# The second expert table's ring of row slots gets eight, the first table's six

### Which function is being tuned?

```python
def peer_ffn(h, w_q, sub_keys, u_tab, v_tab):
    def block(xb):                                    # 128 tokens
        q = (xb @ w_q).reshape(T, PEER_HEADS, 2, PEER_QDIM // 2)
        s = jnp.einsum('thpd,hpkd->thpk', q, sub_keys)
        s_top, i_top = lax.top_k(s, PEER_TOPK)
        ...
        best, pos = lax.top_k(cand.reshape(T, PEER_HEADS, PEER_TOPK * PEER_TOPK), PEER_TOPK)
        experts = jnp.take_along_axis(cand_idx..., pos, axis=-1)
        gate = jax.nn.softmax(best, axis=-1)
        act = jax.nn.gelu(jnp.einsum('thkd,td->thk', u_tab[experts], xb))
        w = (gate * act).astype(xb.dtype)
        return jnp.einsum('thk,thkd->td', w, v_tab[experts])
```

### Which lines change?

The sizes of the two rings change places. The arena keeps its length; the border between the two rings moves by two slots. Since six does not divide the sixteen experts of a head, a u slot is now taken from the running number of the row (`n`), as the v slots already were, on POOL and on DVE. The order in which rows are issued and used is as before.

```diff
-UR, VR = 8, 6
+UR, VR = 6, 8
...
                         if n >= UR:
                             pool.wait_ge(*S.at(layer, "g_ud", n - UR + 1))
                         column = (g % PH) * TOPK + k
-                        pool.indirect_dma_start(uring[:, k % UR, :], None, a["peer_u"],
-                                                bass.IndirectOffsetOnAxis(ap=idx[:, column:column + 1], axis=0)).then_inc(s_u[k % UR], 16)
+                        slot = (SLOTS * NB * layer + n) % UR
+                        pool.indirect_dma_start(uring[:, slot, :], None, a["peer_u"],
+                                                bass.IndirectOffsetOnAxis(ap=idx[:, column:column + 1], axis=0)).then_inc(s_u[slot], 16)
...
-                        dve.wait_ge(s_u[k % UR], 16 * (n // UR + 1))
+                        dve.wait_ge(s_u[n % UR], 16 * (n // UR + 1))
                         col = (g % PH) * TOPK + k
-                        dve.tensor_tensor_reduce(uring[:, k % UR, :], uring[:, k % UR, :], x, 1.0, 0.0, ALU.mult, ALU.add,
+                        dve.tensor_tensor_reduce(uring[:, n % UR, :], uring[:, n % UR, :], x, 1.0, 0.0, ALU.mult, ALU.add,
                                                  actv[:, col:col + 1]).then_inc(S["g_ud"], 1)
```

### Where does the old version spend its time?

The page is one execution under the profiler, slowest core; times in us unless marked ns, Lnnn a source line. Parts: engine busy times, 40 slices in busy tenths (PEclk is TensorE's granted clock), DMA queues, the critical chain, the costliest instruction groups (busy, mean ns, idle before and its releaser), DMA issues. The chain is left out here.

```text
span 4464.1 us, 37845 instructions
## 1 busy us (share of the span) xinstructions
PE 2906.7 (65%) x11858; PEld 1293.8 (29%) x11858; DVE 2865.5 (64%) x6913; ACT 822.3 (18%) x1944; POOL 2805.4 (63%) x2575
## 2 busy tenths in 40 slices
PE   7656886579778566555755666557969555555555
PEld 5434542245433111112411314434435111111111
DVE  2597869577689655657556515577779656655651
ACT  3221423125111012112201203221501001100100
POOL 0055677557777657777677560155766777777774
PEclk8868898789989777877877788778989777776768
DMA  7689999999999999999999992579999999999997
GB/s 238 236 307 378 345 380 341 359 361 357 397 362 389 404 409 395 389 369 367 350 372 379 359 342 66 187 264 359 364 398 361 375 372 398 386 372 364 378 390 273
DMA packets 549397, 1550.28 MB, mean 347 GB/s; under 512 B 86726, under 2 KB 202160, under 8 KB 549200
## 3 DMA queue, kind: packets, MB, share of 16 engines
q0 software_dynamic: 369568, 1345.63, 79.4%
q1 hardware_dynamic: 179632, 202.23, 13.5%
HBM read 1545.52 MB, written 2.16 MB: 347 GB/s over the span
## 5 line engine op out<-in xcount | busy, mean ns | idle before, releaser
L1286 PE MATMUL PS<-arena,spread 128*32 128x512 f32 x5120 | 1626.7, 777 | 1066.8 <-DMA arena<-in_peer_v_dram,turned_i 1061.9
L1656 DVE CUSTOM_DVE_ANT_0 arena<-arena,H2V 128x1024 f32<-128x1024 f32 x1280 | 1538.0, 1223 | 934.0 <-DMA arena<-in_peer_u_dram,lists 928.3
L645 POOL DMA_INDIRECT arena<-in_peer_u_dram,lists x1280 | 1385.0, 1082 | 837.3 <-issue 379.9
L659 POOL DMA_INDIRECT arena<-in_peer_v_dram,turned_i x1280 | 1413.1, 1104 | 766.0 <-PE PS L1286 436.9
L1286 PEld LDWEIGHTS PS<-arena,spread 128*32 128x32 f32 x5120 | 323.4, 127 | 2169.4 <-issue 2146.6
L1236 PE MATMUL PS<-hTl,arena 128*128 128x128 f32 (+2 forms) x1280 | 251.6, 358 | 40.2 <-DMA arena<-in_peer_w_q_dram 38.6
L684 ACT ACTIVATE arena<-PS 128x128 f32<-128x128 f32 (+3 forms) x246 | 113.6, 462 | 751.8 <-PE PS L1236 518.5
L1236 PEld LDWEIGHTS PS<-hTl,arena 128*128 128x128 f32 x1280 | 198.5, 208 | 85.5 <-DMA arena<-in_peer_w_q_dram 41.8
L684 ACT ACTIVATE spread<-turned_w 32x16 f32<-32x16 f32 x320 | 72.0, 225 | 761.5 <-DVE turned_w L1672 709.9
L1055 PE MATMUL PS<-arena 128*128 128x256 f32 x784 | 186.9, 395 | 17.2 <-DMA arena<-in_w_in_dram 14.1
L923 ACT ACTIVATE lists<-lists 128x16 f32<-128x16 f32 x80 | 17.2, 215 | 856.0 <-DVE lists L1634 855.6
(11 more groups left out here) (167 smaller groups left out, 2769.0 us busy)
## 6 DMA issues: line engine op xcount, KB each, us to landing
arena<-in_peer_w_q_dram SPq DMA_DIRECT2D x56, 1024.0 KB, 15.4
arena<-in_w_mod_dram SPq DMA_DIRECT2D x48, 1024.0 KB, 8.3
arena<-in_w_out_dram SPq DMA_DIRECT2D x28, 1024.0 KB, 12.4
arena<-in_w_in_dram SPq DMA_DIRECT2D x26, 1024.0 KB, 10.3
arena<-in_peer_u_dram,lists POOLq DMA_INDIRECT x1280, 6.6
arena<-in_peer_v_dram,turned_i POOLq DMA_INDIRECT x1280, 6.6
arena<-modd SPq DMA_DIRECT2D x21, 512.0 KB, 9.9
arena<-in_w_in_dram SPq DMA_DIRECT2D x40, 256.0 KB, 10.4
```

What stands on the lines that cost most here:

```text
L645: pool.indirect_dma_start(uring[:, k % UR, :], None, a["peer_u"], bass.IndirectOffsetOnAxis(ap=idx[:, column:column + 1], axis=0)).then_in ...
L659: pool.indirect_dma_start(vring[:, slot, :], None, a["peer_v"], bass.IndirectOffsetOnAxis(ap=turned_i[:, pair % TKS, i:i + 1], axis=0)).th ...
L1286: mm = pe.matmul(PS[WIN * c:WIN * (c + 1), j, :], spread[:, i * WIN:(i + 1) * WIN], vring[:, slot, j * 512:(j + 1) * 512], start=(pair % P ...
L1656: dve.tensor_tensor_reduce(uring[:, k % UR, :], uring[:, k % UR, :], x, 1.0, 0.0, ALU.mult, ALU.add, actv[:, col:col + 1]).then_inc(S["g_u ...
```

### How long did it take before?

| | |
|---|---|
| time, median of 3 runs | 4475.21 us (4446.78 to 4480.22) |
| the profiled execution, its own time | 4466.13 us |
| its span in the profile | 4464.1 us |
| granted TensorE clock, mean | 0.802 of full speed |
| busy: PE, DVE, POOL, ACT | 2906.7, 2865.5, 2805.4, 822.3 us |
| DMA: bytes, mean rate | 1550.28 MB, 347 GB/s |
| of these the indirect gathers' queue | 1345.63 MB, 79.4% of the 16 DMA engines' span |
| L645, issue of u gathers (POOL) | 1280, 1082 ns each |
| L659, issue of v gathers (POOL) | 1280, 1104 ns each |
| a gather, issue to landing, median | 6.6 us |
| L1656 on DVE, product of a u row | 1280, 1223 ns and 82 ns each |
| L1286 on PE, sums of v rows | 5120 matmuls, 777 ns each, 1066.8 us idle before them, 1061.9 us of it for v rows to land |

### Faster or slower?

The kernel now needs 0.58% less time.

The changed kernel takes 4446.49 us (median of 20 runs, 4404.47 to 4469.99) against 4472.82 us for the kernel before in the same rounds: ratio 0.9942, 95% interval 0.9922 to 0.9961. That is 26 us less. Its profiled execution took 4444.83 us with a span of 4442.8 us, against 4466.13 and 4464.1 us before, so the two traces differ by 21 us.

A forecast was written before the change was run, and what follows sets the result against it. The prediction took POOL's one-by-one gathers, with nearly full DMA engines behind them, to bound the expert loops. Of net 105 us less waiting, over half absorbed, it counted 40 us: 4475 - 40 = 4435 us, range 4385 to 4500 us.

The forecast's parts named there:

- the surest part: V-only end of layer 0, POOL waiting 54.5 us for PE at 315 GB/s DMA rate, and layer 1's like end.
- The 54.5 us of waiting: POOL's wait for PE that the prediction placed in the v-only end of layer 0.
- The 40 us: Whole kernel: the total gain counted after DMA engines absorb over half of the 105 us, 4475 to 4435 us.
- 105 us of waits: Whole kernel: the net drop in POOL's slot waits, from a v gain of 215 us and a u loss of 110 us.
- the short one: V ring: POOL waits 436.9 us for v slots, 81.4 us for u slots; PE frees v slots late.
- waits for v slots falling by 215 us: Two more v slots cut POOL's v waits from 436.9 to about 220 us.
- waits for u slots rising by 110 us: Two fewer u slots, with DVE bursts of 7 to 10 us, raise u waits from 81.4 to about 190 us.
- The step that failed: Over half of the net 105 us less POOL waiting is absorbed by DMA engines that were already full.
- The strongest way to the other side: DVE bursts overrun six u slots in nearly every head: u waits +250 us, v held up, about 4530 us; slower: chance 0.16.

### Why was the prediction right, and for what reasons it was not?

A u gather fetches 128 rows of the first table (`peer_u`) into one slot, a v gather 128 rows of the second (`peer_v`). Each layer has a start with u gathers alone, a long stretch in which POOL issues v and u gathers in turn, and an end with 48 v gathers alone.

The main cause of the 26 us is this v-only end of each layer. With six slots the two ends took 78.9 and 80.3 us, with eight 61.7 and 62.5 us, 35 us less together. The kernel before with eight slots in these ends alone, its rings otherwise 8 and 6, took 4439.86 us, ratio 0.9940; the changed kernel with the waits of six slots in these ends alone took 4470.01 us, ratio 1.0002. So the gain is there and nowhere else that these runs can resolve.

Why six are too few there and eight enough can be estimated from rows; no run measured the parts one by one. POOL can issue a row in 1.24 us (0.94 us and a gap of 0.30). With six slots a row took 79 / 48 = 1.65 us, so a turn of the ring took 6 x 1.65 = 9.9 us: a median of 5.6 us until the row has landed, the wait for the second row of the pair, and the pair's sum on PE, mostly 1.91 us and up to 3.5 us. Eight slots at 1.24 us are 9.9 us, just that turn. With v rows of half the width, which land after a median of 3.7 us, six slots were enough too (62.1 and 62.0 us). The granted clock is at most a small part of it. It was 0.91 and 0.85 in the ends of the kernel before, where PE stood up to 3.3 us between pairs (so part of the matmuls ran at the lower of its two levels, 1.2 GHz instead of 2.4), and 0.98 and 0.94 after. But with the waits of six slots and a clock of 0.98 an end still took 76.1 us.

Point by point:

- The total was forecast as 4435 us and measured as 4446.49 us. The side was right; the gain was forecast as 40 us and measured as 26 us, which is 0.6%, so the outcome is the one within 1% that had the chance of 0.44.
- That the v-only ends are the surest part was right: they gave the whole gain. Their price was not read off correctly. The 54.5 us of waiting named for the end of layer 0 were read from a window that begins 95 us ahead of that end; only 25.2 us of it stood in the end, and layer 1's end held 26.3 us more. They fell to 5.5 and 5.3 us.
- That the total came near is in part luck. The 40 us were what was left of 105 us of waits, most of which were looked for over the whole kernel; in the stretches where both tables are issued in turn the time moved by 5.6 us, and the u-only starts cost 8.8 us more.
- That the v ring was the short one in the long stretch, with waits for v slots falling by 215 us and waits for u slots rising by 110 us, had the signs right and the sizes wrong: -267 and +198 us over the whole kernel. The loss was undersized because the 81.4 us of waits for u slots before stood almost all in the u-only starts. In the stretches issued in turn there were 0.3 us of them before and 170.4 us after; with both rings at six slots there were 63.4 us, so over half of the 170 us came only once POOL stood less for v slots.
- The step that failed is that over half of what POOL no longer waits is absorbed by DMA engines that are already full. There was little to absorb: the waits for slots in the stretches issued in turn were 336 us before and 308 us after and mostly changed owner (v -198, u +170), as POOL issues strictly in turn and a stand for one table gives time for slots of the other to come free. Of the 28 us less, issues that took 23 us longer ate most. With both rings at six slots the sum of these waits was 339 us, although two slots were gone. Nor did the full DMA engines set the pace. With the second table's rows cut to half their width the gathers moved a quarter less, the rate in 3500 to 4000 us was 271 instead of 383 GB/s, and these stretches went only from 3643.4 to 3599.8 us. Most of their time is POOL's own: issuing and fixed gaps are 3310 of 3646 us before and 3333 of 3640 us after.
- The strongest way to the other side, u waits growing by 250 us and holding v up, came close in its wait (+198 us) and not in its price: two u slots fewer alone cost 29 us by the medians (4498.4 against 4469.04 us) and 23 us by the ratio of 1.0051 (interval 1.0017 to 1.0084), of which the u-only starts show 8 and the stretches in turn 11.

Open: what would shorten the stretches in turn. POOL's issues fill most of them, but no run changed the issue time alone, and it is no constant: with half-width v rows waits for slots fell by 155 us and the issues took 113 us longer.

### What carries over to other kernels?

Size a ring by the stretch in which only its own stream runs: slots times the issue interval has to cover one turn (land, wait for the partner, use), and take this turn from that stretch, not from the average. Where one engine issues two streams strictly in turn, waits for slots of the one are partly paid back by the other, so a sum of waits over the kernel overstates what slots are worth. Slots of a stream that has ended can be lent to the one that still runs: that alone gave ratio 0.9940 here.

### What did the runs show of the hardware?

A POOL gather issue often takes longer beside DVE's product (two SBUF inputs of 128 x 1024). In the kernel before, the 1079 issues that started while a product ran took 1.288 us on average, up to 2.23 us, though a third of them took under 1.0 us; the 1481 others took 0.951 us, and the 242 with DVE idle all along 0.937 us. Timeline of the kernel before, where products run back to back:

```profile
1307.49 1.23 DVE L1656 CUSTOM_DVE_ANT_0 arena<-arena,H2V 128x1024 f32<-128x1024 f32 x1
1308.09 1.44 POOL L659 DMA_INDIRECT arena<-in_peer_v_dram,turned_i  x1 [0.30 <-issue]
1308.64 1.22 DVE L1656 CUSTOM_DVE_ANT_0 arena<-arena,H2V 128x1024 f32<-128x1024 f32 x1
...
1309.79 1.22 DVE L1656 CUSTOM_DVE_ANT_0 arena<-arena,H2V 128x1024 f32<-128x1024 f32 x1
1309.83 1.99 POOL L645 DMA_INDIRECT arena<-in_peer_u_dram,lists  x1 [0.30 <-issue]
...
1312.12 0.94 POOL L659 DMA_INDIRECT arena<-in_peer_v_dram,turned_i  x1 [0.30 <-issue]
```

The Trainium skill, page "SBUF — State Buffer", section "SBUF: two separate sides", says that DVE and GpSimd share a pair of SBUF ports under an exclusive lock, which a DVE instruction with two SBUF inputs takes against a GpSimd instruction that reads SBUF. GpSimd is the engine called POOL here. The trace fits that in part: the issues that started inside a product are longer (1.288 against 0.951 us), but a third of them took under 1.0 us, which a lock held for the whole product would not give. No run here took the second input away, so it is not shown as the cause.

A DMA busy share of 0.98 to 1.02 was no sign of a limit here. The same engines moved 404 GB/s in the v-only ends after the change at a share of 1.02, and 383 GB/s in 3500 to 4000 us before at 1.00. The stretches with both tables' gathers in turn, of which that window is a part, took 3643.4 us, and 3599.8 us with a quarter fewer bytes gathered. Bytes were not without effect: v rows of half the width landed sooner (a median of 4.6 us after issue instead of 6.6) and halved the waits for v slots (336 to 176 us).
